# Forget-gate attention ahead of differential attention, and the retention's rotation moved to GpSimd

### What does this kernel compute?

```python
def hybrid_mixer(xn, w_in, b_forget, lq1, lk1, lq2, lk2, subln_g, ret_gn_g, w_out, layer_idx):
    proj = xn @ w_in
    qa, ka, va, qb, kb, vb, fb, qc, kc, vc, gc = jnp.split(proj, ...)
    # differential attention: 8 score maps of 256x256, pairs subtracted, then a norm per head
    o = causal_block_attention(qa, ka, va, HEAD_DIM ** -0.5)
    o_a = o[:, :, 0] - lam * o[:, :, 1]
    o_a = merge_heads(rmsnorm(o_a, subln_g) * (1.0 - lam_init))
    # forget-gate attention: 4 heads, logits shifted by cumulative log gates
    cum = jnp.cumsum(jax.nn.log_sigmoid(fb + b_forget), axis=1)
    o_b = causal_block_attention(qb, kb, vb, FOX_DIM ** -0.5, cum)
    # retention: 4 heads, rotary on q and k, no softmax, group norm, gate
    qr = rotary(qc); kr = rotary(kc) * (RET_DIM ** -0.5)
    o_c = silu(gc) * (head_groupnorm(retention_chunkwise(qr, kr, vc)) * ret_gn_g)
    return jnp.concatenate([o_a, o_b, o_c], axis=-1) @ w_out
```

### Which lines change?

The projection groups of the mixer now come in the order qkb, vf, qa, ka, va, qkc, vgc, and the weight loads with them. The first group accumulates in banks 2 and 3. The four forget-gate tasks run first, the eight differential tasks after them; lc is 2. The last differential norm is made in the step of the last task. The rotation of the retention's q and k runs on GpSimd, with its scratch in the place of QB and KB, and the transposes that need it come two steps later. The retention's first step follows vgc directly.

```diff
@@ tensor(): order of the attention tasks
             def attend2(l):
                 def ready(i):
-                    return (("ka", l) if i < 8 else ("qkb", l)) in lane.flags
+                    return (("qkb", l) if i < 4 else ("ka", l)) in lane.flags
 
                 def place(i):
 
-                    return ("diff", i // 4, i % 4) if i < 8 else ("fox", i // 2 - 4, i % 2)
+                    return ("fox", i // 2, i % 2) if i < 4 else ("diff", i // 4 - 1, i % 4)
...
-                    free[0] = smk2.at(l, i)
+                    free[0] = free[1] = smk2.at(l, i)
...
-                    if i in (3, 7):
+                    if i == 7:
                         lane.side.append(diff_norm(l, t))
                     if i == 11:
-                        lane.flags.add(("fox", l))
-
-                return lane.soft(12, 3, False, ready, score, turn, value)
+                        next(diff_norm(l, t))
+
+                return lane.soft(12, 2, False, ready, score, turn, value)
@@ tensor(): order of the projections (scalar() and vector() alike)
-                for kp, t in group(("in2", l, "qa"), 512):
+                for kp, t in group(("in2", l, "qkb"), 512, banks=(2, 3)):
...
                     if (kp, t) == (1, 0):
-                        task = begin(qk_task(l, "qa", False))
-                free[4], free[5] = e2.at(l, "qa", 0), e2.at(l, "qa", 1)
+                        task = begin(qkb_task(l))
+                free[2], free[3] = e2.at(l, "qkb", 0), e2.at(l, "qkb", 1)
                 lane.side.insert(0, task)
                 lane.tick()
                 for kp, t in group(("in2", l, "vf"), 260):
                     pass
                 free[4], free[5] = lfe.at(l, 0), lfe.at(l, 1)
+                lane.side.append(attend2(l))
                 lane.side.insert(0, fox_gate(l))
                 lane.tick()
...
                 lane.fine = True
+                for name in ("qa", "ka"):
+                    for kp, t in group(("in2", l, name), 512):
+                        if (kp, t) == (1, 0):
+                            task = begin(qk_task(l, name, False))
+                    free[4], free[5] = e2.at(l, name, 0), e2.at(l, name, 1)
+                    lane.side.insert(0, task)
+                    lane.tick()
                 for kp, t in group(("in2", l, "va"), 512):
                     pass
                 free[4], free[5] = e2.at(l, "va", 0), e2.at(l, "va", 1)
-                lane.tick()
-                for kp, t in group(("in2", l, "qkb"), 512):
-                    if (kp, t) == (1, 0):
-                        task = begin(qkb_task(l))
-                free[4], free[5] = e2.at(l, "qkb", 0), e2.at(l, "qkb", 1)
-                lane.side.insert(0, task)
                 lane.tick()
...
                 for kp, t in group(("in2", l, "vgc"), 512):
                     pass
                 free[4], free[5] = e2.at(l, "vgc", 0), e2.at(l, "vgc", 1)
+                lane.until(("scored", l))
+                lane.side.append(retention(l))
                 lane.tick()
-                lane.until(("dn", l, 1), ("scored", l))
+                lane.until(("dn", l, 1))
                 lane.fine = False
-
-                lane.side.append(retention(l))
                 half(("mx", l), MIX, 0, (dn.at(l, 1), None))
                 for n in range(2):
                     bk = (4, 2)[n]
-                    if n:
-                        lane.until(("fox", l))
@@ tensor(): tasks wait more steps before their transposes
             def qk_task(l, name, dst_rot):
                 yield
                 yield
-                pe.wait_ge(*(rot2.at(l) if dst_rot else e2.at(l, name, 1)))
+                for _ in range(2 if dst_rot else 0):
+                    yield
+                pe.wait_ge(*(rot2.at(l, 1) if dst_rot else e2.at(l, name, 1)))
...
             def qkb_task(l):
-                yield
-                yield
+                for _ in range(4):
+                    yield
@@ the rotation: taken out of vector()'s qk_task, put into gpsimd()
-                if rot:
-                    for t in range(T):
...
-                        dve.tensor_tensor(p1, z4, A, ALU.mult)
-                        dve.tensor_tensor(p2[:, :, 0:32], z4[:, :, 32:64], B[:, :, 0:32], ALU.mult)
-                        dve.tensor_tensor(p2[:, :, 32:64], z4[:, :, 0:32], B[:, :, 32:64], ALU.mult).then_inc(*own.inc())
-                        dve.wait_ge(*own.now())
-                        m = dve.tensor_tensor(z4, p1, p2, ALU.add)
...
+            for l in range(2):
+                for t in range(T):
...
+                    pool.wait_ge(*e2.at(l, "qkc", t))
+                    if t:
+                        pool.wait_ge(*rot2.at(l, 0))
+                    pool.tensor_tensor(p1, z4, A, ALU.mult)
+                    pool.tensor_tensor(p2[:, :, 0:32], z4[:, :, 32:64], B[:, :, 0:32], ALU.mult)
+                    pool.tensor_tensor(p2[:, :, 32:64], z4[:, :, 0:32], B[:, :, 32:64], ALU.mult).then_inc(*own.inc())
+                    pool.wait_ge(*own.now())
+                    pool.tensor_tensor(z4, p1, p2, ALU.add).then_inc(*rot2.inc(l, t))
```

More of the change, by code:

```diff
@@ L204, in plan @@
     for l in range(2):
-        for name, c0, n in (("qa", 0, 512), ("vf", 2048, 260), ("ka", 512, 512), ("va", 1024, 512),
-                            ("qkb", 1536, 512), ("qkc", 2308, 512), ("vgc", 2820, 512)):
+        for name, c0, n in (("qkb", 1536, 512), ("vf", 2048, 260), ("qa", 0, 512), ("ka", 512, 512), ("va", 1024, 512),
+                            ("qkc", 2308, 512), ("vgc", 2820, 512)):
             up(("in2", l, name), dr["w_in_2"][l], c0, n)
@@ L326, in program @@
         ZT2 = ar(8736, 1024).rearrange("p (t n) -> p t n", t=2)
-        R1, R2 = ar(9760, 512), ar(10272, 512)
+        R1, R2 = ar(3072, 512), ar(3584, 512)
         SC3 = ar(12288, 2048).rearrange("p (b n) -> p b n", b=4)
@@ L455, in program @@
         (lame, rth), (lama, lamd, rtl) = (par_a.part(x) for x in ("lame", "rth")), (par_v.part(x) for x in ("lama", "lamd", "rtl"))
-        e2 = sig("e2", 2, ("qa", "vf", "ka", "va", "qkb", "qkc", "vgc"), 2)
-        H2X = ("qa", "ka", "qb", "kb", "qkc")
-        hx2, q2h, q2v, rot2 = sig("hx2", 2, H2X, 2), sig("q2h", 2, H2X), sig("q2v", 2, H2X), sig("rot2", 2)
+        e2 = sig("e2", 2, ("qkb", "vf", "qa", "ka", "va", "qkc", "vgc"), 2)
+        H2X = ("qb", "kb", "qa", "ka", "qkc")
+        hx2, q2h, q2v, rot2 = sig("hx2", 2, H2X, 2), sig("q2h", 2, H2X), sig("q2v", 2, H2X), sig("rot2", 2, 2)
         lfe, fz, fl, lf, fxc, cum = sig("lfe", 2, 2), sig("fz", 2), sig("fl", 2), sig("lf", 2), sig("fxc", 2), sig("cum", 2)
@@ L546, in sync @@
                     if was == "lent":
-                        sp.wait_ge(*dm.at(1, 11))
                         sp.wait_ge(*ret.at(1))
@@ L573, in gpsimd @@
                 pool.dma_start(rows_dr[e * P:e * P + P, :], ZERO).then_inc(d_zero, 16)
+            own = Own(sem("p_step"))
+            for l in range(2):
+                for t in range(T):
+                    z4, p1, p2 = (x.rearrange("p (h d) -> p h d", h=8) for x in (ZT2[:, t, :], R1, R2))
+                    A = rotA[:, t, :].unsqueeze(1).to_broadcast([P, 8, 64])
+                    B = rotB[:, t, :].unsqueeze(1).to_broadcast([P, 8, 64])
+                    pool.wait_ge(*e2.at(l, "qkc", t))
[6 more added lines that the diff above has]
+                    pool.tensor_tensor(z4, p1, p2, ALU.add).then_inc(*rot2.inc(l, t))
             pool.wait_ge(d_zero, 16 * NE)
@@ L953, in score @@
                     nk = (t + 1) * P
-                    if i in (0, 8):
-                        for name in ("qa", "ka") if i == 0 else ("qb", "kb"):
+                    if i in (0, 4):
+                        for name in ("qb", "kb") if i == 0 else ("qa", "ka"):
                             pe.wait_ge(*q2h.at(l, name))
@@ L986, in value @@
                     bank(ob)
-                    if i == 0:
+                    if i == 4:
                         pe.wait_ge(*e2.at(l, "va", 1))
@@ L1253, in tensor @@
                 free[4], free[5] = lfe.at(l, 0), lfe.at(l, 1)
+                lane.side.append(attend2(l))
                 lane.side.insert(0, fox_gate(l))
                 lane.tick()
-                for kp, t in group(("in2", l, "ka"), 512):
-                    if (kp, t) == (1, 0):
-                        task = begin(qk_task(l, "ka", False))
-                free[4], free[5] = e2.at(l, "ka", 0), e2.at(l, "ka", 1)
-                lane.side.append(attend2(l))
-                lane.side.insert(0, task)
-                lane.tick()
-                lane.fine = True
+                lane.fine = True
+                for name in ("qa", "ka"):
[5 more added lines that the diff above has]
+                    lane.tick()
                 for kp, t in group(("in2", l, "va"), 512):
@@ L1309, in tensor @@
                 lane.drain()
-                half(("mx", l), MIX, 1, (dm.at(l, 11), ret.at(l)))
```

(72 more changed lines are left out.)

### What does the profiler show before the change?

The page is one execution under the profiler, slowest core; times in us unless marked ns, Lnnn a source line. Parts: engine busy times, 40 slices in busy tenths (PEclk is TensorE's granted clock), DMA queues, the critical chain, the costliest instruction groups (busy, mean ns, idle before and its releaser), DMA issues.

```text
span 2506.2 us, 29327 instructions
## 1 busy us (share of the span) xinstructions
PE 2421.3 (97%) x11568; PEld 2009.2 (80%) x11568; DVE 1782.9 (71%) x2244; ACT 1521.9 (61%) x1970; POOL 27.4 (1%) x37
## 2 busy tenths in 40 slices
PE   8999999999999998989999889999999999999997
PEld 7888788788878887778887768888888888888885
DVE  5655655566465555655555759999999999999995
ACT  5454544444455445554446648777877777877774
POOL 0000000000000000000000000000000000000000
PEclk9999999999999999999999989999999999999999
DMA  8454565554545554335555349999999999999982
GB/s 282 149 168 135 186 217 185 170 166 152 168 130 194 185 177 160 106 117 186 175 186 175 101 177 356 375 383 377 386 378 381 380 386 378 381 385 382 377 337 77
DMA packets 267802, 612.00 MB, mean 244 GB/s; under 512 B 12384, under 2 KB 17350, under 8 KB 267660
## 3 DMA queue, kind: packets, MB, share of 16 engines
q1 hardware_dynamic: 263324, 594.57, 67.1%
q0 software_dynamic: 4320, 15.49, 1.6%
q10 hardware_dynamic: 16, 0.00, 0.0%
HBM read 599.25 MB, written 11.01 MB: 243 GB/s over the span
## 4 chain that ended last, share of the span: by engine, by line
PE 88%; DVE 6%; ACT 4%; issue 1%; DMA 0%; SPq 0%; ACTq 0%; DVEq 0%
PE PS L626 27%; PE PS L628 27%; PE PS L627 27%; DVE WL L1858 2%; ACT WH L1370 1%; PE PS L686 1%; PE PS L731 1%; PE PS L1116 1%; PE PS L815 1%; PE PS L801 1%; PE PS L695 1%; PE PS L770 1%; ACT AR L1638 0%; DVE sm L2303 0%; ACT XN L1392 0%
## 5 line engine op out<-in xcount | busy, mean ns | idle before, releaser
L1858 DVE TENSOR_TENSOR WL<-raw,WH 128x1024 fp32r<-128x1024 f32 (+2 forms) x798 | 930.5, 1210 | 327.3 <-ACT WH L1370 322.4
L1370 ACT CAST WH<-raw 128x1024 fp32r<-128x1024 f32 (+2 forms) x798 | 790.7, 1042 | 305.2 <-PE PS L628 303.5
L626 PE MATMUL PS<-WH,XTH 128*128 128x512 f32 (+2 forms) x2368 | 941.4, 398 | 19.7 <-DVE XTL L1867 7.0
L628 PE MATMUL PS<-WH,XTL 128*128 128x512 f32 (+2 forms) x2368 | 920.4, 389 | 0.0
L627 PE MATMUL PS<-WL,XTH 128*128 128x512 f32 (+2 forms) x2368 | 918.6, 388 | 0.0
L626 PEld LDWEIGHTS PS<-WH,XTH 128*128 128x128 f32 x2368 | 447.3, 189 | 113.6 <-issue 16.6
L628 PEld LDWEIGHTS PS<-WH,XTL 128*128 128x128 f32 x2368 | 446.5, 189 | 93.7
L627 PEld LDWEIGHTS PS<-WL,XTH 128*128 128x128 f32 x2368 | 447.7, 189 | 84.7
L1858 DVE TENSOR_TENSOR WL<-AR,WH 128x1024 fp32r<-128x1024 f32 x332 | 389.4, 1220 | 24.6 <-ACT WH L1370 23.5
L1370 ACT CAST WH<-AR 128x1024 fp32r<-128x1024 f32 x332 | 332.3, 1052 | 61.5 <-PE PS L628 61.3
L626 PE MATMUL PS<-WH,HTH 128*128 128x512 f32 x792 | 309.3, 391 | 5.9 <-DVE HTL L2039 4.5
(11 more groups left out here) (317 smaller groups left out, 1413.4 us busy)
## 6 DMA issues: line engine op xcount, KB each, us to landing
raw<-in_w_in SPq DMA_DIRECT2D x92, 1024.0 KB, 5.2
raw<-in_moe_w_gate SPq DMA_DIRECT2D x57, 1024.0 KB, 7.3
raw<-in_moe_w_up SPq DMA_DIRECT2D x57, 1024.0 KB, 7.3
AR<-in_moe_w_down SPq DMA_DIRECT2D x56, 1024.0 KB, 7.8
raw<-in_moe_w_down SPq DMA_DIRECT2D x56, 1024.0 KB, 7.7
AR<-in_moe_w_gate SPq DMA_DIRECT2D x55, 1024.0 KB, 7.4
AR<-in_moe_w_up SPq DMA_DIRECT2D x55, 1024.0 KB, 7.5
raw<-in_w_up SPq DMA_DIRECT2D x32, 1024.0 KB, 5.7
```

Of the source, the lines that this page charges most:

```text
L626: pe.matmul(o, lh, rh, start=start, stop=False, skip_group_check=True)
L628: return pe.matmul(o, ll, rh, start=False, stop=stop, skip_group_check=True)
L1370: act.copy(WH[:, i % WR, c], slots[s][:, c]).then_inc(*wh.inc(i, h))
L1858: dve.tensor_tensor(WL[:, i % WR, c], slots[s][:, c], WH[:, i % WR, c].bitcast(F32), ALU.subtract).then_inc(*wl.inc(i, h))
```

### What were the times without the change?

| | before |
|---|---|
| time, median of 3 runs | 2510.73 us (2508.25 to 2510.91) |
| the profiled execution's own time | 2507.52 us |
| its span | 2506.2 us |
| PE busy | 2421.3 us (97%) |
| DVE busy | 1782.9 us (71%) |
| ACT busy | 1521.9 us (61%) |
| POOL busy | 27.4 us (1%) |
| chain that ended last, by engine | PE 88%, DVE 6%, ACT 4%, issue 1% |

### What was expected?

TensorE was taken to bound the kernel; 4.9 us of waits and 1.5 us of clock a layer plus 1.4 us in layer 0, about 14 us, less 2 us a layer, left 10 us: 2501 us, range 2489 to 2511.

### Did it help?

The edit hardly moved the run time (-0.48%).

| | before | after |
|---|---|---|
| time, median of 5 runs | 2508.92 us (2508.25 to 2510.91) | 2497.16 us (2496.31 to 2499.08) |
| ratio, 95% interval | | 0.9952 (0.9937 to 0.9966) |
| span of the profiled execution | 2506.2 us | 2495.0 us |

The account below looks back on a forecast made before the run.

Parts of the forecast that it names:

- Where the loss was: End of each layer's mixer: TensorE idle 7.55 of 32 us in layer 0, 8.89 in layer 1, granted clock averaging 0.84.
- What wins it: Mixer's task order: forget-gate tasks under qa and ka, differential ones ending inside vgc, nearly remove waits of 4.9 us a layer.
- The waits that should go: Mixer's end: TensorE's 3.1 us for ScalarE's copy of the probabilities and 1.8 us for VectorE's masking should nearly go.
- The clock was mis-sized: Mixer's end: 1.5 us a layer gained from the clock, whose average of 0.84 over 32 us is 5.1 us, partly idle.
- The first group's banks: Layer 0's mixer: putting the first group in two other banks removes the 1.4 us wait for the scaled projection.
- The new waits: Mixer: forget gate's cumulative sum, needed in its own step, and last normalization before the output projection; 2 us a layer allowed.
- The way to slower: Two-step pipeline: ScalarE and VectorE late at most of 24 tasks, 0.7 us each, 17 us, giving 2518 us; slower: chance 0.10.

### Why was the prediction right, and where it was not?

The time was within the range, and near the forecast: 2501 us was forecast from a time of 2510.73 us before, 2497.16 us measured, a gain of 11.8 us for 10. But the account that led to it gave the gain to the wrong part, and its terms were off in ways that made up for each other: TensorE's idle time fell by 5.8 us, where 7.2 were forecast (4.9 a layer and 1.4, less 2 a layer), and the clock gave 6.4 us for 3. That the sum came out near was partly luck.

- **Where the loss was.** The prediction placed it at the end of each layer's mixer, in waits and a lowered clock. That holds: between the same two events the two mixers became 6.54 and 5.65 us shorter, which is the whole gain, and the end of each mixer went from a mean granted clock of 0.84 to the full level.
- **What wins it: this step failed.** The prediction gave the gain to the order of the tasks, with 4.9 us of waits a layer, gave the rotation's move no term at all, and counted the two-step pipeline only as a cost. With the new order alone (three pipeline steps, rotation on VectorE) the kernel took 2511.39 us, slower than before (ratio 1.0011, 1.0002 to 1.0020). With the other two parts in the old order it took 2510.36 us, no gain. Putting only the rotation back on VectorE gave 2508.28 us, and only the three steps 2504.49 us. The main cause is that the three parts together clear the chain VectorE, ScalarE, TensorE at the mixer's end, and each taken away brings waits back into it. The order takes the forget-gate tasks from behind the last projection; left there with the other two parts, they keep waits of 2.6 and 1.5 us in layer 0, and a differential task gets one of 2.9 us. The rotation's move takes 4.1 us a layer from in front of the last task's maximum, so that TensorE's wait for the probabilities falls from 6.4 to 2.1 us. The two steps put the last product and the norm behind it inside the last projection, so that the wait behind that norm falls from 3.6 to 1.1 us.
- **The waits that should go.** Of the two in layer 0, the one of 1.8 us for the masks of the forget-gate scores is gone. The one of 3.1 us did not nearly vanish: the products with the values still wait 2.1 us for a copy of the probabilities, and now also 1.6 us for the projected values.
- **The clock was mis-sized.** It was put at 1.5 us a layer; TensorE's busy time for the same matmuls fell by 3.46 and 2.97 us. From the first scores on, no stretch of 10 us of either mixer after shows less than the full level; the start of the mixer, where the kernel before had the full level, has 0.87 in layer 0 and 0.83 in layer 1. The Trainium skill says in "TensorE: Matmul & The Clock Gate", section "HAM oscillation — how this bites in real kernels", that waits which are not hidden throttle the clock again, so that the matmuls behind them run slow: the traces agree, with a granted clock of 0.66 around the wait of 6.4 us when the rotation is back on VectorE, and 1.00 in the changed kernel, where that wait is 2.1 us.
- **The first group's banks.** They were to save layer 0's wait of 1.4 us. That wait went, and the wait for the forget gate's first addition behind it grew from 0.9 to 2.3 us. With the first group back in its old banks alone the kernel took 2501.51 us, 4.3 us slower than the change. In layer 0 the waits at the mixer's start were 5.1 us for 3.2 us, but most of that difference is a wait for the cumulative sum (2.5 us for 0.9) which is as long in two kernels with the new banks (the one with three steps and the one with the rotation in one piece on VectorE); in layer 1 the waits were the same, and 3.0 us more of busy time is clock. Why the banks are worth 4.3 us stays open.
- **The new waits.** 2 us a layer were allowed. The cumulative sum of the forget gates makes TensorE wait 0.9 us in layer 0 and 2.5 us in layer 1; behind the last norm it waits 1.1 us, where the same product waited 0.8 us before. Taken over both layers the allowance was about right for these two. But other waits came that had no term: the first addition (1.4 us more in layer 0) and the projected values (1.6 us a layer).
- **The way to slower.** It was that two pipeline steps are too few for ScalarE and VectorE. The waits for copies of the probabilities did not multiply with two steps; the kernel with three steps is 7.3 us slower.

What stays open: how much of the rotation's cost on VectorE, 11.1 us in one piece, is its place. Split over two steps of VectorE it gave 2504.61 us, 3.7 us back, and TensorE's wait of 6.4 us became 2.6 in both layers. Nor was the two-step pipeline or the rotation's move tried alone in the old order, and the smaller parts that came with the new order (the last norm in the step of the last task, the earlier start of the retention) were not set apart.

### What carries over to other kernels?

Where engines pass small tasks on in a fixed order, look at what stands in front of the operation that another engine waits for, and not at how busy the engine is: 4.1 us on VectorE, 71% busy over the span, cost 5.6 us a layer, and at least part of that because one maximum stood behind them. Parts of a change that clear the same chain have to be judged together: the order alone was worth nothing, and so were the other two without it. And a wait of TensorE costs more than its length when the clock falls behind it: about half of this gain was matmuls that ran faster.

### What did the runs show of the hardware?

- The clock did not follow the length of a single wait alone. In layer 1 a wait of 2.5 us for the cumulative sum was followed by a stretch with a mean granted clock of 0.83 in the changed kernel and 0.66 in the kernel with the first group in its old banks, whose longer waits in that layer were otherwise the same.
- Where the clock falls also sets how long the next wait is. In layer 0 of the changed kernel it fell in front of the wait for the cumulative sum: after the wait of 2.3 us for the first addition, seven of the next twelve products took 0.63 us each instead of 0.39, TensorE came later, and the wait was 0.9 us. In the kernel with three pipeline steps the same twelve products all ran fast, the wait was 2.5 us, and the slow products stood behind it. In both, VectorE had the sum ready 5.9 us after the first of the twelve. So a shorter wait is not by itself a gain. The changed kernel, and the wait in the kernel with three steps:

```profile
988.80 0.63 PE L639 MATMUL PS<-WH,XTH 128*128 128x512 f32 x1
...
993.11 1.04 PE L708 MATMUL PS<-CF,AR 128*66 128x128 f32 x8 [0.89 <-DVE AR L2245]
```

```profile
PE PS L708 <- DVE AR L2245: 2.5, 1, 2.5
```

- The rotation on GpSimd took, in layer 0 for the second tile, 1.28, 0.72, 0.74 and 1.29 us for operations that take 0.69, 0.42, 0.42 and 0.69 us on VectorE, and it came off VectorE but not free: while it ran, a VectorE product of one column by one took 1.06 us, against 0.16 us otherwise, and a scaling of two columns 0.66 and 0.76 us, against 0.17:

```profile
1055.15 1.06 DVE L2308 TENSOR_TENSOR sm<-sm 128x1 f32<-128x1 f32 x1
...
1058.28 0.66 DVE L2295 TENSOR_SCALAR sm<-sm 128x2 f32<-128x2 f32 x1
...
1059.03 0.16 DVE L2308 TENSOR_TENSOR sm<-sm 128x1 f32<-128x1 f32 x1
...
1061.25 0.76 DVE L2295 TENSOR_SCALAR sm<-sm 128x2 f32<-128x2 f32 x1
```

The Trainium skill says in "SBUF — State Buffer", section "Who interferes with whom", that a VectorE instruction with two inputs in SBUF contends with a GpSimd instruction that reads SBUF, and that the later one waits until the first is through. The trace agrees for the product: its 1.06 us end at 1056.21, where GpSimd's first operation of 1.92 us from 1054.27 ends, at 1056.19. The delays were not all free. VectorE's busy time in layer 0's mixer fell from 85.64 to only 83.55 us, though 4.1 us of work had left it. And ScalarE waited 0.95 us for the scaling of 0.76 us at 1061.25; behind the exponentials that follow stands the copy for which TensorE waits 2.1 us.
